# Residual layer with product-key experts: the block end moved behind a head, and the last head's rows split 7 to 9

## What was changed

1. `finish(0)` runs on VectorE behind the whole of head 8 (dot products, weights, route, value rows), no longer ahead of it; ScalarE's square root of that block end moves with it.
2. `vsum[1]` is no longer set to zero by VectorE between the blocks; ScalarE writes the zeros of both `vsum` ahead of head 0, and counts them once, and VectorE waits for that count ahead of head 0's dot products, where it had waited for it ahead of the value rows.
3. In head 15 VectorE adds 7 value rows and TensorE 9 (4 and 12 in all others).
4. Head 15 no longer routes a head 16, and ScalarE no longer copies its scores.
5. ScalarE runs a square root on a constant ahead of the last `final_deviation`.

The loops over heads are split for this; the body of a head is otherwise as it was.

```diff
@@ -55,6 +55,8 @@
 NPAIR = 4
 DVE_ROWS = (2, 5, 8, 11)
 PE_ROWS = tuple(k for k in range(PK) if k not in DVE_ROWS)
+LAST_DVE_ROWS = (2, 4, 6, 8, 10, 12, 14)
+LAST_PE_ROWS = tuple(k for k in range(PK) if k not in LAST_DVE_ROWS)
 NPE = len(PE_ROWS)
 NDIAG = 8
@@ -700,29 +703,43 @@
             await_taken(act, ("sc", 3))
             act.wait_ge(peer_zeros, 1)
 
-            s.copy(vsum[0].rearrange("p (a n) -> p a n", a=4), zeros.unsqueeze(1).to_broadcast([P, 4, 512])).then_inc(
-                vsum_zeroed, 1)
-
             for b in range(TB):
-                with act.Fori(0, PH // 2) as r:
-                    for par in range(2):
-                        it = r * 2 + (PH * b + par)
-                        act.wait_ge(top_ready, it + 1)
-                        s.activation(gexp[:, par, :], tops[:, par, :], ACT.Exp, bias=ntop[:, par:par + 1],
-                                     accum_out=gsum[:, par:par + 1]).then_inc(gexp_ready, 1)
-
-                        s.copy(flat, tokbuf[:, bass.ds(it * 256 + 256, 256)]).then_inc(stage_ready, 1)
-                        act.wait_ge(dots_done, it + 1)
-                        s.activation(gel[:, par, :], dots[:, par, :], ACT.Gelu_apprx_tanh).then_inc(gel_ready, 1)
-                        act.wait_ge(hk_ready, it + 1)
-                        for j, k in enumerate(PE_ROWS):
-
-                            act.wait_ge(v_started, it * NPE + (j + 2))
-                            n = (par * NPE + j) % NDIAG
-                            s.mul(diag[:, n // 4, n % 4, :], ident[:, :], hk[:, par, k:k + 1]).then_inc(diag_ready, 1)
-
+                ins = s.copy(vsum[b].rearrange("p (a n) -> p a n", a=4), zeros.unsqueeze(1).to_broadcast([P, 4, 512]))
+            ins.then_inc(vsum_zeroed, 1)
+
+            def head(it, par, on_pe, stage_next=True):
+
+                act.wait_ge(top_ready, it + 1)
+                s.activation(gexp[:, par, :], tops[:, par, :], ACT.Exp, bias=ntop[:, par:par + 1],
+                             accum_out=gsum[:, par:par + 1]).then_inc(gexp_ready, 1)
+                if stage_next:
+                    s.copy(flat, tokbuf[:, bass.ds(it * 256 + 256, 256)]).then_inc(stage_ready, 1)
+                act.wait_ge(dots_done, it + 1)
+                s.activation(gel[:, par, :], dots[:, par, :], ACT.Gelu_apprx_tanh).then_inc(gel_ready, 1)
+                act.wait_ge(hk_ready, it + 1)
+                for j, k in enumerate(on_pe):
+
+                    act.wait_ge(v_started, it * NPE + (j + 2))
+                    n = (par * NPE + j) % NDIAG
+                    s.mul(diag[:, n // 4, n % 4, :], ident[:, :], hk[:, par, k:k + 1]).then_inc(diag_ready, 1)
+
+            def final_deviation(b):
                 act.wait_ge(var_ready, 4 * TB + b + 1)
                 s.activation(rstd[:, b:b + 1], rstd[:, b:b + 1], ACT.Sqrt).then_inc(std_ready, 1)
+
+            with act.Fori(0, PH // 2) as r:
+                for par in range(2):
+                    head(r * 2 + par, par, PE_ROWS)
+            head(PH, 0, PE_ROWS)
+            final_deviation(0)
+            head(PH + 1, 1, PE_ROWS)
+            with act.Fori(1, PH // 2 - 1) as r:
+                for par in range(2):
+                    head(r * 2 + (PH + par), par, PE_ROWS)
+            head(2 * PH - 2, 0, PE_ROWS)
+            head(2 * PH - 1, 1, LAST_PE_ROWS, stage_next=False)
+            s.activation(root_warm[:, :], ones[:, 0:1], ACT.Sqrt)
+            final_deviation(1)
@@ -1101,40 +1118,49 @@
                 normalise(b, xres[:, b, :], xres[:, b, :], gain=bc[BC_G], offset=bc[BC_B],
                           half_done=lambda ins: ins.then_inc(out_ready, 1))
 
+            def head(it, par, b, on_dve):
+
+                for k in range(PK):
+                    slot = slot_of(k)
+                    dve.wait_ge(row_landed[slot], it * 64 + 16 * (k // NGR + 1))
+                    v.scalar_tensor_tensor(out=gathered[:, slot, :], in0=gathered[:, slot, :], scalar=1.0,
+                                           in1=u2[:, b, :], op0=ALU.mult, op1=ALU.mult,
+                                           accum_out=dots[:, par, k:k + 1]).then_inc(slot_free[slot], 1)
+                dve.wait_ge(gexp_ready, it + 1)
+                v.reciprocal(gsum[:, par:par + 1], gsum[:, par:par + 1]).then_inc(dots_done, 1)
+                dve.wait_ge(dots_done, it + 1)
+                dve.wait_ge(gel_ready, it + 1)
+                v.scalar_tensor_tensor(out=hk[:, par, :], in0=gexp[:, par, :], scalar=gsum[:, par:par + 1],
+                                       in1=gel[:, par, :], op0=ALU.mult, op1=ALU.mult).then_inc(hk_ready, 1)
+                if on_dve is DVE_ROWS:
+                    route(it + 1, 1 - par)
+                dve.wait_ge(hk_ready, it + 1)
+                for n, k in enumerate(on_dve):
+                    slot = slot_of(k)
+                    dve.wait_ge(row_landed[slot], it * 64 + (32 + 16 * (k // NGR + 1)))
+                    v.scalar_tensor_tensor(out=vsum[b], in0=gathered[:, slot, :], scalar=hk[:, par, k:k + 1],
+                                           in1=vsum[b], op0=ALU.mult, op1=ALU.add).then_inc(vsum_added, 1)
+                    dve.wait_ge(vsum_added, it * len(DVE_ROWS) + (n + 1))
+                    dve.sem_inc(slot_free[slot], 1)
+
             route(0, 0)
-            for b in range(TB):
-                if b > 0:
-                    steps.mark(v.memset(vsum[b], 0.0))
+            dve.wait_ge(vsum_zeroed, 1)
+            steps.restart()
+            with dve.Fori(0, PH // 2) as r:
+                for par in range(2):
+                    head(r * 2 + par, par, 0, DVE_ROWS)
                 steps.restart()
-                with dve.Fori(0, PH // 2) as r:
-                    for par in range(2):
-                        it = r * 2 + (PH * b + par)
-                        for k in range(PK):
-                            slot = slot_of(k)
-                            dve.wait_ge(row_landed[slot], it * 64 + 16 * (k // NGR + 1))
-                            v.scalar_tensor_tensor(out=gathered[:, slot, :], in0=gathered[:, slot, :], scalar=1.0,
-                                                   in1=u2[:, b, :], op0=ALU.mult, op1=ALU.mult,
-                                                   accum_out=dots[:, par, k:k + 1]).then_inc(slot_free[slot], 1)
-                        dve.wait_ge(gexp_ready, it + 1)
-                        v.reciprocal(gsum[:, par:par + 1], gsum[:, par:par + 1]).then_inc(dots_done, 1)
-                        dve.wait_ge(dots_done, it + 1)
-                        dve.wait_ge(gel_ready, it + 1)
-                        v.scalar_tensor_tensor(out=hk[:, par, :], in0=gexp[:, par, :], scalar=gsum[:, par:par + 1],
-                                               in1=gel[:, par, :], op0=ALU.mult, op1=ALU.mult).then_inc(hk_ready, 1)
-
-                        route(it + 1, 1 - par)
-                        dve.wait_ge(hk_ready, it + 1)
-                        if b == 0:
-                            dve.wait_ge(vsum_zeroed, 1)
-                        for n, k in enumerate(DVE_ROWS):
-                            slot = slot_of(k)
-                            dve.wait_ge(row_landed[slot], it * 64 + (32 + 16 * (k // NGR + 1)))
-                            v.scalar_tensor_tensor(out=vsum[b], in0=gathered[:, slot, :], scalar=hk[:, par, k:k + 1],
-                                                   in1=vsum[b], op0=ALU.mult, op1=ALU.add).then_inc(vsum_added, 1)
-                            dve.wait_ge(vsum_added, it * len(DVE_ROWS) + (n + 1))
-                            dve.sem_inc(slot_free[slot], 1)
-                    steps.restart()
-                finish(b)
+            head(PH, 0, 1, DVE_ROWS)
+            finish(0)
+            head(PH + 1, 1, 1, DVE_ROWS)
+            steps.restart()
+            with dve.Fori(1, PH // 2 - 1) as r:
+                for par in range(2):
+                    head(r * 2 + (PH + par), par, 1, DVE_ROWS)
+                steps.restart()
+            head(2 * PH - 2, 0, 1, DVE_ROWS)
+            head(2 * PH - 1, 1, 1, LAST_DVE_ROWS)
+            finish(1)
@@ -1415,21 +1441,27 @@
...
+                def head(it, par, on_pe):
+
+                    for m, k in enumerate(on_pe):
+                        n = (par * NPE + m) % NDIAG
...
+                with pe.Fori(0, PH // 2 - b) as r:
                     for par in range(2):
...
+                        head(r * 2 + (PH * b + par), par, PE_ROWS)
+                if b == 1:
+                    head(2 * PH - 2, 0, PE_ROWS)
+                    head(2 * PH - 1, 1, LAST_PE_ROWS)
```

More of the change, by code:

```diff
@@ L247, in build_layer @@
         hk = sb("hk", [P, 2, PK])
+        root_warm = sb("root_warm", [P, 1])
         ropet = sm[:, :, :].rearrange("p u n -> p (u n)")
@@ L1417, in _ @@
                     last.then_inc(v_started, NDIAG)
-                with pe.Fori(0, PH // 2) as r:
-                    for par in range(2):
[L1420 to L1432, removed]
+                def head(it, par, on_pe):
```

(18 more changed lines are left out.)

## What the kernel has to compute

```python
def peer(u, w_pq, sub_keys, u_tab, v_tab):
    B, S, D = u.shape
    q = (u @ w_pq).reshape(B, S, PEER_HEADS, 2, PEER_KEY_DIM // 2)
    s = jnp.einsum('bshpd,hpnd->bshpn', q, sub_keys).astype(jnp.float32)
    s1, i1 = lax.top_k(s[..., 0, :], PEER_TOPK)
    s2, i2 = lax.top_k(s[..., 1, :], PEER_TOPK)
    cand_s = (s1[..., :, None] + s2[..., None, :]).reshape(B, S, PEER_HEADS, PEER_TOPK * PEER_TOPK)
    cand_i = (i1[..., :, None] * N_KEYS + i2[..., None, :]).reshape(B, S, PEER_HEADS, PEER_TOPK * PEER_TOPK)
    top_s, pick = lax.top_k(cand_s, PEER_TOPK)
    eidx = jnp.take_along_axis(cand_i, pick, axis=-1)
    g = jax.nn.softmax(top_s, axis=-1)
    nb = (B * S) // TOK_BLOCK
    uf = u.reshape(nb, TOK_BLOCK, D)
    ef = eidx.reshape(nb, TOK_BLOCK, PEER_HEADS, PEER_TOPK)
    gf = g.reshape(nb, TOK_BLOCK, PEER_HEADS, PEER_TOPK)

    def apply(args):
        xb, eb, gb = args
        act = jax.nn.gelu(jnp.einsum('thkd,td->thk', u_tab[eb], xb).astype(jnp.float32))
        hk = (gb * act).astype(xb.dtype)
        return jnp.einsum('thk,thkd->td', hk, v_tab[eb])

    return lax.map(apply, (uf, ef, gf)).reshape(B, S, D)

        # in reference(), after u2 = layer_norm(x) * (1.0 + sc2) + sh2
        y_ffn = peer(u2, w_pq[l], peer_sub_keys[l], peer_u[l], peer_v[l])
        x = layer_norm(DEEPNORM_ALPHA * x + (1.0 + gt2) * y_ffn) * ln2_g[l] + ln2_b[l]
```

## Baseline

| what | before |
|---|---|
| time, median of 3 runs (lowest to highest) | 2075.58 us (2069.37 to 2077.41) |
| the profiled execution's own time / its span | 2069.37 us / 2069.4 us |
| busy share of the span: TensorE, VectorE, ScalarE, GpSimd | 69%, 63%, 11%, 44% |
| DMA rate in most slices from 828 us on | 421 to 423 GB/s |
| DMA rate in the slice of the block end (1397 to 1449 us) | 324 GB/s |
| DMA share in 1405-1410, 1420-1425, 1425-1430 us | 1.01, 0.00, 0.99 |
| DMA share in 2042-2043, 2043-2044, 2044-2045, 2045-2050 us | 1.02, 0.81, 0.12, 0.00 |
| TensorE waits for query weight pieces (`lru<-in_w_pq_dram`), 640-800 us | 12.0 us |

### One profiled run, no edit

The page is one execution under the profiler, slowest core; times in us unless marked ns, Lnnn a source line. Parts: engine busy times, 40 slices in busy tenths (PEclk is TensorE's granted clock), DMA queues, the critical chain, the costliest instruction groups (busy, mean ns, idle before and its releaser), DMA issues.

```text
span 2069.4 us, 13188 instructions
## 1 busy us (share of the span) xinstructions
PE 1427.7 (69%) x4160; PEld 743.4 (36%) x4160; DVE 1303.4 (63%) x1904; ACT 230.6 (11%) x475; POOL 916.4 (44%) x648
## 2 busy tenths in 40 slices
PE   5799999999996899384483583571834835726636
PEld 0256885445444785131131231230311312312313
DVE  4578588752016433758658659568686586595685
ACT  0110203003003002011010010010110100100100
POOL 2211011101000213757657657664577576676671
PEclk9999999999998999796796786886877868868868
DMA  9899679973443678999999999997999999999995
GB/s 345 335 375 384 241 271 338 383 287 130 154 143 103 238 283 333 422 421 422 422 422 422 422 422 422 422 422 324 413 421 422 422 422 421 422 421 423 421 422 234
DMA packets 148922, 733.26 MB, mean 354 GB/s; under 512 B 13793, under 2 KB 16017, under 8 KB 82577
## 3 DMA queue, kind: packets, MB, share of 16 engines
q0 software_dynamic: 99840, 637.57, 75.5%
q1 hardware_dynamic: 43104, 88.09, 12.1%
q10 hardware_dynamic: 5936, 7.07, 1.0%
HBM read 730.59 MB, written 2.10 MB: 354 GB/s over the span
## 4 chain that ended last, share of the span: by engine, by line
PE 46%; DMA 24%; issue 14%; POOL 8%; DVE 6%; ACT 1%; another core or an unknown queue 0%; DVEq 0%; POOLq 0%; ACTq 0%
PE ps L1427 22%; DMA arena<-in_peer_u_dram,eidx 16%; PE ps L1179 9%; PE ps L1187 8%; POOL arena L470 7%; DVE arena L1115 4%; DMA arena<-in_w_in_dram 3%; DMA arena<-in_w_ada_dram 3%; PE ps L1214 2%; DMA arena<-in_peer_v_dram,eidx 2%; PE ps L1380 1%; DMA lru<-in_w_pq_dram 1%; PE ps L1150 1%; PE ps L1195 1%; PE ps L1396 0%
## 5 line engine op out<-in xcount | busy, mean ns | idle before, releaser
L1427 PE MATMUL ps<-arena,sm 128*128 128x512 f32 x1536 | 698.8, 618 | 549.2 <-ACT sm L722 548.5
L1115 DVE SCALAR_TENSOR_TENSOR arena<-arena,tokbuf 128x2048 f32<-128x2048 f32 x256 | 585.7, 2292 | 235.7 <-DMA arena<-in_peer_u_dram,eidx 235.3
L1427 PEld LDWEIGHTS ps<-arena,sm 128*128 128x128 f32 x1536 | 303.3, 199 | 944.6 <-issue 943.6
L470 POOL DMA_INDIRECT arena<-in_peer_u_dram,eidx x256 | 440.4, 1720 | 315.5 <-PE ps L1427 101.7
L470 POOL DMA_INDIRECT arena<-in_peer_v_dram,eidx x256 | 386.1, 1508 | 235.2 <-PE ps L1427 139.4
L782 DVE SCALAR_TENSOR_TENSOR arena<-arena,sT 128x512 f32<-128x512 f32 x300 | 225.6, 752 | 72.9 <-DMA arena<-in_w_ada_dram 63.6
L1132 DVE SCALAR_TENSOR_TENSOR lru<-arena,hk,lru 128x2048 f32<-128x2048 f32 x64 | 150.5, 2352 | 165.3 <-DMA arena<-in_peer_v_dram,eidx 164.7
L412 POOL DMA_DIRECT2D arena<-in_w_ada_dram x96 | 73.2, 764 | 355.8 <-DVE arena L782 279.2
L1179 PE MATMUL ps<-arena,uT 128*128 128x512 f32 x512 | 224.6, 598 | 4.0 <-DMA arena<-in_w_in_dram 3.0
L1179 PEld LDWEIGHTS ps<-arena,uT 128*128 128x128 f32 x512 | 96.9, 191 | 126.4 <-issue 117.3
L1187 PE MATMUL ps<-uT,arena 128*128 128x256 f32 x512 | 114.1, 386 | 1.4 <-ACT sm L573 0.9
(11 more groups left out here) (215 smaller groups left out, 810.9 us busy)
## 6 DMA issues: line engine op xcount, KB each, us to landing
arena<-in_w_ada_dram POOLq DMA_DIRECT2D x96, 1024.0 KB, 10.7
arena<-in_w_in_dram SPq DMA_DIRECT2D x48, 1024.0 KB, 12.1
arena<-in_w_out_dram SPq DMA_DIRECT2D x16, 1024.0 KB, 5.0
lru<-in_w_pq_dram SPq DMA_DIRECT2D x13, 1024.0 KB, 6.3
arena<-in_peer_u_dram,eidx POOLq DMA_INDIRECT x256, 11.5
arena<-in_peer_v_dram,eidx POOLq DMA_INDIRECT x256, 11.5
arena<-in_w_pq_dram SPq DMA_DIRECT2D x3, 1024.0 KB, 5.0
xres<-in_x_dram SPq DMA_DIRECT2D x2, 1024.0 KB, 7.2
```

The lines of the kernel that those rows point to most:

```text
L470: g.indirect_dma_start(out=gathered[:, s, :], out_offset=None, in_=rows, in_offset=bass.IndirectOffsetOnAxis(ap=eidx[:, par, k:k + 1], axi ...
L1115: v.scalar_tensor_tensor(out=gathered[:, slot, :], in0=gathered[:, slot, :], scalar=1.0, in1=u2[:, b, :], op0=ALU.mult, op1=ALU.mult, accu ...
L1427: last = t.matmul(y[:, j * 512:(j + 1) * 512], diag[:, n // 4, n % 4, :], gathered[:, slot, j * 512:(j + 1) * 512], start=False, stop=Fals ...
```

## Expected

The prediction took the kernel to be bound by its gathers from the first head on. Its terms, 28 - 10 - 4 = 14 us slower, gave 2090 us, between 2081 and 2099 us.

## Measured

New time over old: 1.0119, so slower.

| kernel | time, median (lowest to highest) | runs | ratio to the kernel before (95% interval) |
|---|---|---|---|
| before | 2075.58 us (2069.37 to 2078.72) | 5 | 1 |
| changed | 2099.26 us (2086.64 to 2103.50) | 5 | 1.0119 (1.0096 to 1.0142) |

The change makes the kernel 1.2% slower, 23.7 us by the medians.

A forecast was written before the change was run, and what follows sets the result against it.

The forecast's parts named there:

- The loss at the first head, without help from the projection: Head 0 to head 1's end: waiting for the zeros ends head 1 at 911.5 us, against 878.43 us, 33.1 us lost.
- TensorE should wait less for query weights, and end about 5 us earlier: Query projection: with 16 gathers fewer beside it, TensorE ends about 5 us earlier, cutting the loss to 28 us.
- the 12.0 us of waits for weights: Query projection: in the strongest opposing case nearly all are gained, the loss shrinks to some 8 us, time 2070 us.
- The block end: Heads 7 to 15: finish(0) behind head 8 cuts 97.3 us to 79.8 us; about 10 us gained net.
- The end: Head 15: no route, last value row near 2044 us, VectorE done 2049.4 us against 2053.14 us; 3.7 us gained.
- The square root warmed early: ScalarE ahead of the last final_deviation: the warmed root gives nothing.

## Afterwards

### Why the prediction came out as it did

The prediction had the right direction and the right cause, and a size that was too small: 14 us slower at 2090 us, in a range up to 2099 us, where the median is 2099.26 us, just outside it and 23.7 us above before.

**The main cause: the moved wait.** The change lets VectorE wait for the zeros of `vsum` ahead of head 0's dot products, which need no zeros. The zeros are written after the query projection, as their memory holds its weights until then. So head 0's dot products, which had run beside the projection from 699.14 us, began at 811.64 us; the 8 slots stayed full, and GpSimd issued no gather for 91.28 us. The gathers set the pace of everything behind (DMA share 1.01), so 16 gathers of 2.49 us each, made beside the projection before, had to be made after it. That is 39.8 us of transfers, of which 34.3 us were lost by the end of head 1's dot products: the kernel before had a hole there too, its next gather going out 12.6 us after the zeros began, while the changed kernel's went out 7.2 us after them. Less these 5.4 us, 34.4 us remain, by estimate. That single wait, moved in the kernel before, cost 31.8 us from the zeros to the end and 34.8 us of the medians; put back in the changed kernel, it gave back 32.0 us from the zeros on and left a kernel faster than the one before by 11.4 us of the medians. With head 0's dot products cut to half their columns, some 17 us less work for VectorE, the late start cost at most 2.0 us less, so it is the missing gathers that count.

The Trainium skill, page "DMA: Bandwidth & Descriptors", section "Rules for kernel authors", says to issue a DMA early, compute, and wait for its semaphore late. The wait of this case is on ScalarE's zeros and not on a DMA, so it does not test that rule; it shows the same for a wait on another engine, as the one line that waits early held back the gathers and cost 31.8 us.

**The loss at the first head, without help from the projection: right.** The prediction counted 33.1 us at head 1's end by setting head 0 on the course that head 8 had after the block end. Counted from the start of the zeros, the changed kernel was 34.3 us behind there (115.3 against 81.0 us). Of the 1.2 us between, 1.0 us lies in head 1, which took 75.8 us. The prediction had put it at 74.8 us, by giving the 5.0 us that heads 9 to 15 of the kernel before had made up to head 9 alone; that head took 75.8 us there too.

**The step that failed: "TensorE should wait less for query weights, and end about 5 us earlier".** It did not. The projection's part behind the first half chunk, from its first matmul to the zeros, took 99.9 us in both kernels (697.57 to 797.46 us, 707.74 to 807.61 us). Nor did the moved wait shorten it elsewhere: the kernel before with that wait alone took 101.9 us for it, and the changed kernel with the wait put back ahead of the value rows 99.5 us, with the finish behind head 8 or ahead of it. Two things were wrong in the step. First, the 12.0 us of waits for weights were read from one line that adds TensorE's 5.6 us and its weight loads' 6.4 us, which are the same waits seen twice. Second, the time did not fit. TensorE's waits before, and then those of the changed kernel with the stretch behind the first of them (start and end, length, busy us and instructions of TensorE, its weight loads, VectorE, ScalarE and GpSimd, granted clock, DMA busy share, GB/s):

```profile
713.82 7.17 PE L1187 MATMUL ps<-uT,lru 128*128 128x256 f32 x32 [2.27 <-DMA lru<-in_w_pq_dram]
724.30 7.17 PE L1187 MATMUL ps<-uT,lru 128*128 128x256 f32 x32 [3.31 <-DMA lru<-in_w_pq_dram]
...
724.51 8.86 PE L1213 MATMUL ps<-uT,lru 128*128 128x256 f32 x32 [2.78 <-DMA lru<-in_w_pq_dram]
734.44 7.17 PE L1213 MATMUL ps<-uT,lru 128*128 128x256 f32 x32 [1.08 <-DMA lru<-in_w_pq_dram]
...
725.00:730.00 5.00, 5.00 (x17) 4.08 (x17) 0.00 (x0) 0.00 (x0) 0.00 (x0) 0.66 1.03 415
```

Both waits of before end by 724.30 us, and by 721 us GpSimd had issued only the 8 gathers that the changed kernel issues there too. The gathers that went away were the ninth, issued at 721.80 us, and later ones, and behind 724.30 us TensorE had no wait for weights left to lose. The waits of the three kernels with head 0's gathers beside the projection add up to 5.6, 5.1 and 5.2 us, those of the three kernels that stop after the first 8 of them to 3.9, 5.9 and 5.3 us. What the changed kernel saved in them, 1.7 us, it lost at once: the group of 32 matmuls behind the first wait took 8.86 us and not 7.17 us, at a mean granted clock of 0.66 in 725 to 730 us, where 1.00 is the level of 2.4 GHz and 0.50 that of 1.2 GHz. All three kernels with the moved wait have one such slow group (8.86, 8.86 and 10.21 us), behind 2.70 to 3.43 us in which TensorE was idle; the three others have none, though TensorE was idle for up to 3.31 us there. So the idle time alone does not explain the fall of the clock, and its cause stays open. The term of 5 us was 0.0 us in the changed kernel. With it at 0 the sum is 19 us; it is the largest part of the miss.

**The block end: right in its mechanism and its sum.** Predicted was a gain of 10 us: head 8 follows head 7 after 79.8 us instead of 97.3 us, and 7.5 us of this are given back, as the old gap had been partly made up and the output store now shares full queues. Measured were 79.6 us and a net 10.4 us. The two parts of the 7.5 us were less good, and their errors cancel by luck: at 79.5 us a head, which heads 3 to 7 of the kernel before took, the seven heads 9 to 15 take 556.8 us, so the old gap was made up by 3.2 us (553.6 us) and not 5.0 us, and the changed kernel lost 4.1 us there (560.9 us) and not 2.5 us. How much of the 4.1 us the output store has is not shown. With the wait put back, having the finish behind head 8 and not ahead of it was worth 8.5 us; what comes from VectorE no longer writing zeros between the blocks (1.76 us of its work before) is in both of those kernels, and from head 7 to head 15 the one with the finish ahead of head 8 takes some 2 us less than the kernel before. The finish took 17.8 us, and no hole opened in the queues.

**The end: a gain of 3.7 us was predicted, 1.9 us measured.** The last value row was put near 2044 us, from the stretch in which the kernel before stopped moving bytes. That is not when a row can be used. In the changed kernel the DMA share falls to 0.43 at 2076 us, but TensorE's last row starts only at 2080.87 us, and VectorE's at 2078.30 us; VectorE's two first steps of the finish, 4.6 us, then end at 2085.41 us, 0.65 us after TensorE's sum. A direct reading was at hand: before, VectorE's last row (the twelfth) landed 27.6 us after the dot products, and three more at 2.49 us put the fifteenth at 35.1 us, against 36.0 us measured. The square root warmed early gave nothing, as predicted: ScalarE loaded the table for it at 2026.65 us before and at 2050.16 us after, and used it at 2060.78 and 2093.09 us, so neither kernel waited for it.

**What is left.** Measured on the profiles from the zeros on, the change costs 22.2 us: 34.3 us lost at the first head, 10.4 us gained at the block end, 1.9 us at the last head. The medians differ by 23.7 us; the opening, up to the first of the projection's matmuls above, varied by 10.9 us over six profiles, so the 1.5 us between lie within what the comparison can tell. Why the opening varies was not tested. In the profiles of the kernel before and of the changed one, TensorE's first stream of weights of the combined projection began at 114.94 and 122.35 us, behind waits for pieces of `w_ada`, so most of the 10.2 us by which the changed kernel's projection started later arose there.

### What to carry to other kernels

A wait hoisted out of a loop body to its top must be checked against what ran before it: ask which work between the new and the old place does not need it, and which engine is fed by that work. When buffers are few, one idle reader stops the transfers, and where transfers set the pace bytes not moved in the shadow of another stage are paid for later, here with 32 us for one line. When a change has several parts, measure each against the stretch where it acts, since a gain of 12 us was hidden here under a loss of 34 us.

### What the runs showed of the hardware

A gather can be used later than the fall of the DMA share tells. At the end of the changed kernel the columns (as in the row with the granted clock of 0.66 above) read

```profile
2075.00:2076.00 1.00, 0.04 (x1) 0.07 (x1) 0.71 (x1) 0.00 (x0) 0.00 (x0) 1.00 0.95 393
2076.00:2077.00 1.00, 1.00 (x3) 0.52 (x4) 0.00 (x0) 0.00 (x0) 0.00 (x0) 1.00 0.43 180
2077.00:2078.00 1.00, 1.00 (x4) 0.47 (x3) 0.00 (x0) 0.00 (x0) 0.00 (x0) 1.00 0.10 41
2078.00:2079.00 1.00, 1.00 (x3) 0.38 (x2) 0.70 (x1) 0.00 (x0) 0.00 (x0) 1.00 0.06 25
```

The last value row is used from 2080.87 us, 4 us after most bytes had moved. A share of 0.06 is that of one DMA engine in 16. The Trainium skill, page "DMA: Bandwidth & Descriptors", section "Latency and other measured facts", says that two of the 16 DMA engines, 7 and 15, are usually slower than the others in traces. The trace here shows that few of the 16 were still at work after 2077 us, and not which.
